# Gated-linear-attention state products moved from ScalarE to VectorE, with regrouped mixer work

**Profile.** The page is one execution under the profiler, slowest core; times in us unless marked ns, Lnnn a source line. Parts: engine busy times, 40 slices in busy tenths (PEclk is TensorE's granted clock), DMA queues, the critical chain, the costliest instruction groups (busy, mean ns, idle before and its releaser), DMA issues. The chain is left out here.

```text
span 1087.2 us, 24199 instructions
## 1 busy us (share of the span) xinstructions
PE 1068.5 (98%) x8956; PEld 1033.5 (95%) x8956; DVE 696.6 (64%) x1035; ACT 570.0 (52%) x967; POOL 272.3 (25%) x340
## 2 busy tenths in 40 slices
PE   6999999999999999999999999999999999999997
PEld 6999999998889999999999999998988899999997
DVE  5666644599775766654476666446999776666443
ACT  6544454576347644454465544545664675444542
POOL 3222220204413422221132222103053142222200
PEclk9999999999789999999999999999999999999999
DMA  7666577353626465656646666763535356655661
GB/s 272 203 191 176 174 219 245 102 173 91 204 78 196 140 194 177 189 151 204 180 125 206 182 180 187 230 184 118 175 110 183 90 189 211 186 179 173 179 184 50
DMA packets 63746, 186.92 MB, mean 172 GB/s; under 512 B 9514, under 2 KB 19762, under 8 KB 63538
## 3 DMA queue, kind: packets, MB, share of 16 engines
q1 hardware_dynamic: 63666, 185.81, 56.0%
HBM read 182.40 MB, written 3.38 MB: 171 GB/s over the span
## 5 line engine op out<-in xcount | busy, mean ns | idle before, releaser
L313 DVE TENSOR_TENSOR w_lo<-raw,w_hi 128x1024 fp32r<-128x1024 f32 (+1 forms) x316 | 410.6, 1304 | 328.2 <-ACT w_hi L303 328.0
L303 ACT ACTIVATE w_hi<-raw 128x1024 fp32r<-128x1024 f32 x336 | 343.0, 1026 | 270.6 <-PE ub L345 200.1
L343 PE MATMUL ub<-hg_hi,w_hi 128*128 128x264 f32 x960 | 280.5, 292 | 0.0
L344 PE MATMUL ub<-hg_lo,w_hi 128*128 128x264 f32 x960 | 276.2, 288 | 0.0
L345 PE MATMUL ub<-hg_hi,w_lo 128*128 128x264 f32 x960 | 275.9, 287 | 0.0
L343 PE MATMUL ub<-act_hi,w_hi 128*128 128x264 f32 x704 | 200.5, 285 | 0.0
L345 PE MATMUL ub<-act_hi,w_lo 128*128 128x264 f32 x704 | 200.0, 284 | 0.0
L344 PE MATMUL ub<-act_lo,w_hi 128*128 128x264 f32 x704 | 199.1, 283 | 0.0
L343 PE MATMUL quad<-hg_hi,w_hi 128*128 128x264 f32 x688 | 196.3, 285 | 0.0
L344 PE MATMUL quad<-hg_lo,w_hi 128*128 128x264 f32 x688 | 194.9, 283 | 0.0
L345 PE MATMUL quad<-hg_hi,w_lo 128*128 128x264 f32 x688 | 194.8, 283 | 0.0
(11 more groups left out here) (252 smaller groups left out, 1327.2 us busy)
## 6 DMA issues: line engine op xcount, KB each, us to landing
raw<-in_w_gu SPq DMA_DIRECT2D x176, 512.0 KB, 4.0
raw<-in_w_dn SPq DMA_DIRECT2D x64, 512.0 KB, 3.9
raw<-in_w_in SPq DMA_DIRECT2D x44, 512.0 KB, 3.8
raw<-in_w_dn SPq DMA_DIRECT2D x32, 384.0 KB, 3.6
raw<-in_w_out SPq DMA_DIRECT2D x16, 512.0 KB, 3.7
pages<-in_cache_k SPq DMA_DIRECT2D x32, 128.0 KB, 3.2
pages<-in_cache_v SPq DMA_DIRECT2D x32, 128.0 KB, 3.0
con<-in_con SPq DMA_DIRECT2D x1, 1448.0 KB
```

The costliest lines, as they stand in the source:

```text
L303: eng.activation(w_hi[:, slot, 0:w], raw[:, slot, 0:w], ACT.Copy).then_inc(*sig("hi_ready", reps))
L313: eng.tensor_tensor(w_lo[:, slot, 0:w], raw[:, slot, 0:w], w_hi[:, slot, 0:w].bitcast(F32), ALU.subtract)\
L343: eng.matmul(out, a_hi, x_hi[:, k0 + k, :], start=(first and k == 0), stop=False)
L344: eng.matmul(out, a_hi, x_lo[:, k0 + k, :], start=False, stop=False)
```

**Timings so far.**

| what | value |
|---|---|
| time, median of 3 runs | 1085.5 us (1084.28 to 1088.98) |
| the profiled execution's own time | 1088.98 us |
| its span | 1087.2 us |
| PE / DVE / ACT / POOL busy | 98% / 64% / 52% / 25% |
| mean granted TensorE clock | 0.989 |

**Computes.**

```python
h = x + 0.5 * post1(SwiGLU1(pre1(x)))
P = preM(h) @ w_in                       # 24 tiles: A | B | C | D
A = silu(layer_norm(causal_depthwise(val * sigmoid(gate), conv_w) + conv_b))
# B, one sample row: s is 32 x 64 per head
s = exp(log_a) * s + outer(k, v);  o = q @ s
# D: softmax(q k / 8 + forget bias) v over past pages and new rows
h = h + postM(concat(A, B, C, D) @ w_out)
h = h + 0.5 * post2(SwiGLU2(pre2(h)))
```

**Patch.** Four products of group B go from per-row ScalarE scalings to single VectorE operations with broadcast operands: `v_diag` (sixteen scalings, now two operations), the decay of the state `st` (eight, now one), `st_tmp` from the outer product (eight, now one) and `st_tmp` times q (eight, now one). The semaphore counts follow. Besides, the taps of the convolution are spread otherwise over the steps, the decode scores on TensorE go from after unit 14 to after unit 15, directly ahead of the outputs of group B, and the two softplus stages and the log-forget chain move to other steps.

```diff
--- before.py
+++ after.py
@@ -95,7 +95,7 @@
 STORES = 12
 WARM = 8
 POOLED = tuple(range(14, 24))
-TAPS = {12: (0, 4), 13: (4, 9), 15: (9, 15), 16: (15, 19), 17: (19, 23), 18: (23, 26), 19: (26, 29), 20: (29, 31)}
+TAPS = {12: (0, 2), 13: (2, 7), 15: (7, 12), 16: (12, 16), 17: (16, 20), 18: (20, 23), 19: (23, 27), 20: (27, 31)}
 
 INIT = {"split_done": RING, "unit_done": RING, "gu_read": 4, "y_scaled": 2, "silu_ready": 2, "act_ready": 2, "act_lo": 2,
         "hg_hi": 8, "h_sq": 8, "h_acc": 9, "hg_ready": 8, "y_acc": 1, "y_sum": 1, "stored": 3}
@@ -573,7 +573,7 @@
 
             def gla_updates(l):
 
-                after(l, b_vx=2 * TD, b_msk=7)
+                after(l, b_vx=2, b_msk=7)
                 for j in range(2):
                     mm = pe.matmul(mb[0][:, :], const("hvt", P * 2)[:, j * P:(j + 1) * P], v_diag[:, j * TD:(j + 1) * TD, :], start=j == 0, stop=j == 1)
                 mm.then_inc(*sig("b_vb"))
@@ -584,7 +584,7 @@
                 mm.then_inc(*sig("b_kv"))
 
             def gla_outputs(l):
-                after(l, b_S=3, b_kvd=TD, b_msk=7, b_qe=1)
+                after(l, b_S=3, b_kvd=1, b_msk=7, b_qe=1)
                 for c in (1, 0, 3, 2):
                     for j in range(2):
                         out = mb[c % 2][:, (c // 2 * 2 + j) * CH:(c // 2 * 2 + j + 1) * CH]
@@ -595,7 +595,7 @@
                             mm = pe.matmul(out[rows(i), :], vtok[rows(c % 2), c // 2, h * DV:(h + 1) * DV],
                                            scores[rows(c % 2), (c // 2 * H + h) * CH:(c // 2 * H + h + 1) * CH], start=c == 0, stop=True)
                 mm.then_inc(*sig("b_o"))
-                after(l, b_prod=TD)
+                after(l, b_prod=1)
                 for b in range(TD):
                     for i in range(2):
                         mm = pe.matmul(mb[2][rows(i), 2 * b:2 * b + 2], st_tmp[:, b, :], const("hv", H * DV)[:, i * DV::2 * DV], start=True, stop=True)
@@ -702,10 +702,9 @@
                     gla_tokens(l)
                 if n == 13:
                     gla_updates(l)
-                if n == 14:
+                if n == 15:
                     decode_scores(l, 0)
                     decode_scores(l, 1)
-                if n == 15:
                     gla_outputs(l)
                 if n == 17:
                     decode_new(l)
@@ -860,15 +859,15 @@
                 act.activation(lv[:, 2 + i % 2, :], lv[:, i % 2, :], ACT.Exp, scale=1 / GLA_TAU).then_inc(*sig("b_E"))
 
             def mix(l, n):
-                if n == 3:
+                if n == 4:
 
                     after(l, b_z=1)
                     softplus(l, soft[:, :], mb[2][:, 0:NT], par[:, PAR["ba"]:PAR["ba"] + 1], "b_sp")
-                if n == 7:
+                if n == 2:
 
                     after(l, proj=2)
                     softplus(l, lft[:, :], proj[0:H, FG, :], par[0:H, PAR["bf"]:PAR["bf"] + 1], "d_sp")
-                if n == 3:
+                if n == 4:
 
                     after(l, proj=3)
                     act.activation(proj[:, BQ, :], proj[:, BQ, :], ACT.Copy, scale=DK ** -0.5).then_inc(*sig("b_qs"))
@@ -885,38 +884,22 @@
                     act.activation(proj[:, AG:AG + 2, :], proj[:, AG:AG + 2, :], ACT.Sigmoid).then_inc(*sig("a_sg"))
                     act.activation(sg[:, :, :], proj[:, BG:BG + 2, :], ACT.Sigmoid).then_inc(*sig("b_sg"))
                     act.preload_act_table_set("natural_log_exp_and_others")
-                if n == 12:
-
-                    after(l, proj=12)
-                    for j in range(2):
-                        for b in range(TD):
-                            act.activation(v_diag[:, j * TD + b, :], const("lvm", CH), ACT.Copy, scale=proj[:, BV + j, TP + b:TP + b + 1])\
-                               .then_inc(*sig("b_vx"))
                 if n == 13:
 
                     after(l, b_vT=1)
                     act.activation(vtok[:, :, :].rearrange("p a b -> p (a b)"), mb[2][:, :], ACT.Copy).then_inc(*sig("b_vt"))
                     after(l, b_kdT=1)
                     act.activation(kdt[:, :, :].rearrange("p a b -> p (a b)"), mb[3][:, 0:TP], ACT.Copy).then_inc(*sig("b_kdt"))
-                    after(l, past=PAST)
-                    for b in range(TD):
-                        act.activation(st[:, b, :], st[:, b, :], ACT.Copy, scale=eb[:, TP + b:TP + b + 1]).then_inc(*sig("b_sde"))
                 if n == 14:
 
-                    after(l, b_vb=1)
-                    for b in range(TD):
-                        act.activation(st_tmp[:, b, :], mb[0][:, b * DV:(b + 1) * DV], ACT.Copy, scale=proj[:, BK, TP + b:TP + b + 1]).then_inc(*sig("b_kvd"))
                     after(l, proj=14, d_qz=1)
+                    for i in range(2):
+                        act.activation(qm[rows(i), i::2, :], proj[rows(i), DQ:DQ + 2, :], ACT.Copy).then_inc(*sig("d_qm"))
                     for j in range(2):
                         for i in range(2):
                             spots = qd[:, 258 * j + i:258 * j + i + 264].rearrange("p (u x) -> p u x", u=2)[:, :, 0:128:32]
                             act.activation(spots[rows(i)], proj[rows(i), DQ + j, TP:NT].rearrange("p (u v) -> p u v", u=2), ACT.Copy)\
                                .then_inc(*sig("d_qd"))
-                    after(l, b_sd=1)
-                    for b in range(TD):
-                        act.activation(st_tmp[:, b, :], st[:, b, :], ACT.Copy, scale=proj[:, BQ, TP + b:TP + b + 1]).then_inc(*sig("b_prod"))
-                    for i in range(2):
-                        act.activation(qm[rows(i), i::2, :], proj[rows(i), DQ:DQ + 2, :], ACT.Copy).then_inc(*sig("d_qm"))
                 if n == 16:
 
                     after(l, b_o=1)
@@ -1132,7 +1115,7 @@
                             dve.scalar_tensor_tensor(out, x, w, y, ALU.mult, ALU.add).then_inc(*sig("a_tap"))
 
             def mix(l, n):
-                if n == 9:
+                if n == 3:
 
                     after(l, d_sp=3, proj=2)
                     log_sigmoid(l, lf[:, :], proj[0:H, FG, :], par[0:H, PAR["bf"]:PAR["bf"] + 1], lft[:, :], "d_lf")
@@ -1162,24 +1145,36 @@
                     after(l, past=PAST)
                     dve.tensor_tensor(a_dec[:, :, :, TAPS_A - 1], proj[:, AV:AV + 2, TP:NT], proj[:, AG:AG + 2, TP:NT], ALU.mult)\
                        .then_inc(*sig("a_in"))
+                if n == 12:
+
+                    after(l, proj=12)
+                    for j in range(2):
+                        dve.tensor_tensor(v_diag[:, j * TD:(j + 1) * TD, :], proj[:, BV + j, TP:NT].unsqueeze(2).to_broadcast([P, TD, DV]),
+                                          const("lvm", CH).unsqueeze(1).to_broadcast([P, TD, CH]), ALU.mult).then_inc(*sig("b_vx"))
                 if n == 13:
 
-                    after(l, b_eb=1)
+                    after(l, past=PAST, b_eb=1)
+                    dve.tensor_tensor(st[:, :, :], st[:, :, :], eb[:, TP:NT].unsqueeze(2).to_broadcast([P, TD, DV]), ALU.mult).then_inc(*sig("b_sde"))
                     dve.tensor_tensor(qe[:, :], proj[:, BQ, 0:TP], eb[:, 0:TP], ALU.mult).then_inc(*sig("b_qe"))
                 if n == 14:
 
-                    after(l, b_kv=1)
+                    after(l, b_kv=1, b_vb=1)
                     for c in range(2):
                         dve.tensor_tensor(state[:, c::2, :], (ub[2], mb[1])[c][:, :].rearrange("p (g v) -> p g v", g=2),
                                           const("hv", H * DV).unsqueeze(1).to_broadcast([P, 2, H * DV]), ALU.mult).then_inc(*sig("b_kvm"))
+                    dve.tensor_tensor(st_tmp[:, :, :], mb[0][:, :].rearrange("p (b v) -> p b v", v=DV),
+                                      proj[:, BK, TP:NT].unsqueeze(2).to_broadcast([P, TD, DV]), ALU.mult).then_inc(*sig("b_kvd"))
                     after(l, b_kvm=2)
                     for c in range(1, 4):
                         if c > 1:
                             after(l, b_S=c - 1)
                         dve.scalar_tensor_tensor(state[:, c, :], state[:, c - 1, :], eb[:, (c + 1) * CH - 1:(c + 1) * CH], state[:, c, :],
                                                  ALU.mult, ALU.add).then_inc(*sig("b_S"))
-                    after(l, b_kvd=TD, b_sde=TD)
+                    after(l, b_kvd=1, b_sde=1)
                     dve.tensor_tensor(st[:, :, :], st[:, :, :], st_tmp[:, :, :], ALU.add).then_inc(*sig("b_sd"))
+                    after(l, b_sd=1)
+                    dve.tensor_tensor(st_tmp[:, :, :], st[:, :, :], proj[:, BQ, TP:NT].unsqueeze(2).to_broadcast([P, TD, DV]), ALU.mult)\
+                       .then_inc(*sig("b_prod"))
                 if n == 16:
 
                     after(l, proj=16)
@@ -1488,10 +1483,10 @@
     "d_dex": 1, "d_vt": 1, "d_ptd": 1, "b_rs": 4, "d_ex": 8, "ym_hi": 8, "a_sq": 1, "d_pt": 4, "a_rsd": 2,
     "d_y": 1, "a_y": 2, "split_done": 168, "par_ready": 1, "gu_read": 88, "z_ready": 24, "h_ready": 24,
```

(4 more changed lines are left out.)

**Estimate beforehand.** TensorE, busy for 98% of the span, sets the time. Waits of 0 to 3.4 us, about 1 us likeliest after the clock dips, gave 1086.5 us, range 1081 to 1091 us, no measurable change (chance 0.70).

**Effect.** The edit cost 0.77% of the run time.

The changed kernel took 1095.68 us (median of 6 runs, 1094.72 to 1097.52) beside 1085.51 us (6 runs, 1084.28 to 1090.40) for the kernel before. The ratio on record is 1.0077 with a 95% interval of 1.0061 to 1.0092, so slower by 0.77%. It rests on more runs of the changed kernel, 19 from 1093.02 to 1097.52 us; the two medians alone would give 1.0094. The profiled execution took 1094.53 us, and its span is 1092.7 us.

What follows compares the result with a forecast made beforehand.

Steps and rivals of the forecast that it cites:

- the decode scores: Now directly ahead of the output matmuls, two runs of small matmuls in one; a clock dip costs about 2.5 us.
- ScalarE's relief: 40 small scalings per layer, about 9.8 us, leave ScalarE; none lie on the path, as TensorE did not wait for them.
- the products on VectorE: Five broadcast products per layer at 0.68 us each add about 3.4 us to an engine full in this stretch.
- the taps that move: Three taps go from before the eighteenth tile to after it: 2.6 us per layer leave early and come back late.
- the low stretches: TensorE's clock dips behind runs of small matmuls and attention scores; expected to stay about as they are.
- the 2.58 us that were idle: VectorE's idle time ahead of an early eviction; it was to take the net 0.8 us added there for free.
- the late wait: At the matmul summing the convolution: 2.6 us come late, about 0.9 us is slack, up to 1.7 us waiting per layer.

**Why the prediction was wrong.**

**What it got right.** It said that TensorE sets the time, that ScalarE's relief is worth nothing, and that the end can only move by TensorE waiting or by its clock. All three held: ScalarE gave up about 19 us of busy time over the two layers (570.0 to 550.6 us) and the kernel became 0.77% slower.

**The step that failed.** It forecast no measurable change, 1086.5 us within 1081 to 1091 us, from a sum of three things: the products on VectorE, the taps that move, and the decode scores. The diff also moves the forget gate's softplus from step 7 to step 2 on ScalarE (step n is an engine's work after unit n of the weights), group B's softplus from step 3 to step 4, and the forget gate's chain from step 9 to step 3 on VectorE. These moves, four conditions in the diff that add no work, got no term at all. They are the main cause of the measured outcome. Alone, in the kernel before, they made it slower by 0.82% (0.61% to 1.02%, 1092.0 us); with them put back, the changed kernel went from 1.0077 to 1.0034 times the kernel before.

**What they cost, by the trace.** The softplus at step 2 needs tile 1, which VectorE had not evicted yet: ScalarE stood 1.62 us, and the rounding of unit 6, the weights of the seventh of the mixer's 24 tiles, went behind the softplus. VectorE stood 2.53 us for that rounding. Then came its own chain, 1.74 us ahead of the eviction of tile 3. The eviction of tile 4, which TensorE needs for unit 6, came 4.4 us later against the mixer's start. In the kernel before it had ended 0.9 us before TensorE needed it; now TensorE stood 3.17 us for it and 0.30 us ahead of the first scores. Behind the wait its clock was at the lower level of 1.2 GHz for some 3 us, which cost 1.7 us in the first layer and 1.5 us in the second. In two layers that is 6.9 us of waits and 3.2 us of clock; a wait of 0.6 us per layer at the forget gate's old place went away, so 8.9 us net, and 0.82% of 1085.5 us is 8.9 us. The agreement is closer than the sum can claim, since it leaves out the low stretches at other places, which come and go. A second estimate rests on the runs: each run's span times its granted clock is about what it would take at full clock. That is 1080.4 us for the moves alone and 1075.2 us for the kernel before in the same series, which makes 5.2 us of waiting; the clock took about 10.1 us and 6.7 us of the two spans, 3.4 us more.

**How the parts share it.** Moving the forget gate's softplus alone made the wait 1.8 us per layer; with group B's softplus late as well and the chain at its old place it was 2.4 us (in the changed kernel with VectorE's chain alone put back), with all three 3.2 us. Group B's softplus alone made none. The times of the single moves are less clear than their waits: 0.28% (-0.02% to 0.59%) for the first, with the clock at full speed behind the wait, and 0.06% (-0.32% to 0.45%) for group B's. By the estimate at full clock they are 3.5 us, beside 3.6 us of waits at unit 6, and 0.5 us.

**The products were priced too low.** The forecast took 0.68 us each, 3.4 us per layer, from one product of that size. They took 6.2 us: the two of the values 2.77 us together, the decay 1.11 us, the product with k 0.67 us and that with q 1.65 us. With 2.6 us of taps gone from the early stretch, 3.6 us and not 0.8 us were added there, more than the 2.58 us that were idle. The slow ones read both operands from SBUF and ran while GpSimd was splitting weights (793.87 to 799.91 us and 808.53 to 811.71 us); the one at 0.67 us, at 806.17 us, read PSUM and ran while GpSimd stood idle. The kernel before has rows that tell the two conditions apart, and they were not used, VectorE first, then GpSimd's splits:

```profile
788.67 1.77 DVE L1161 TENSOR_TENSOR a_pad<-proj 128x512 f32<-128x512 f32 x1
799.75 1.28 DVE L1173 TENSOR_TENSOR state<-quad,con 128x512 f32<-128x512 f32 x2
```

```profile
787.14 2.74 POOL L321 TENSOR_TENSOR w_lo<-raw,w_hi 128x512 fp32r<-128x512 f32 x2 [29.90 <-ACT w_hi L303]
799.46 2.54 POOL L321 TENSOR_TENSOR w_lo<-raw,w_hi 128x512 fp32r<-128x512 f32 x2 [1.10 <-ACT w_hi L303]
```

Beside a split, the product with two operands in SBUF took 1.77 us, and the two that read PSUM (L1173, one row for both) 0.68 us each. The row of 0.68 us that the forecast took has both operands in SBUF too, but GpSimd was idle then. The Trainium skill, in "GPSIMD Engine Reference", section 1 (Specifications), states that GpSimd's SBUF interfaces are shared with VectorE and contend with its instructions that have two SBUF inputs; by that rule these products contend with GpSimd's splits, and the rows agree (1.77 us beside a split, 0.68 us without one), but no run here moved GpSimd's work away.

**Where the rest of the loss is.** With the forget gate's order put back, 0.34% (0.12% to 0.55%) stays. TensorE's waits in that kernel are 1.1 us for the last taps, 1.6 us at the transposes (0.2 us in the kernel before) and 2.2 us for the norm of group B, in the two layers together. The first is the late wait of up to 1.7 us per layer that was forecast, in the right place; spreading the taps as before did not remove it (1.4 us in one layer). The second and the third were not forecast. The trace gives a chain for the third: the queue that loads the weights waits in order for the decode scores ahead of its loads of cached values, and its wait there grew from 24.7 to 30.5 us, ScalarE's waits for weights in the mixer from 2.0 to 26.0 us, and group B's square stands behind such a rounding on ScalarE. That this follows from putting the decode scores later was read from the traces; neither the scores nor the products were tried alone. The parts do not add up: 0.82% for the moves and 0.34% for the rest make 1.16%, and the whole measured 0.77%. A likely reason is luck in the runs of the kernel before: none of the six in that series falls below 1084 us, where 9 of 19 in another lay at 1078.3 to 1080.9 us. By the estimate at full clock the changed kernel comes to 1084.4 us, about 9 us above the kernel before, and the parts make 5.2 and 3.1 us.

**The clock.** The forecast had the low stretches stay about as they are. Those at the old places came and went: the mean granted clock of the first mixer was 0.90 in the profiled execution before and 0.97 after, that of the second 0.98 and 0.97. The first mixer before had a third low stretch, from 301 to 308 us at 0.51, that the forecast did not count. The new ones stood behind a wait that the forecast did not have.

**What to carry to other kernels.**

When work moves to an earlier step of an engine that works in order, price what it waits for there and what stands behind it: 1.5 us of softplus, moved without adding work, held up a rounding, then an eviction, then TensorE. Every move in a diff needs a term, the small conditions too; here they were worth more than the four products that the diff is mostly made of. And take the price of an instruction from a row with the same operands and the same neighbours on the other engines.

**What the runs showed of the hardware.**

A wait of TensorE can cost more than itself: with 3.2 us of standing ahead of unit 6 the granted clock was 0.50 to 0.51 for 3 us or more in both mixers, in the changed kernel and in the one with the moves alone. With 2.4 us it fell in one mixer of two, and with 1.8 us it stayed at 1.00 in both. The times of the kernel before fall into three groups: its 19 runs in one series lay at 1078.3 to 1080.9 us (9), 1084.0 to 1085.0 us (5) and 1088.2 to 1091.1 us (5). Each run's granted clock is on record, and it tells the groups apart: 0.996 to 0.999, 0.993, and 0.986 to 0.989. Span times granted clock lies at 1073.3 to 1075.7 us in all 19, so nearly all of their spread of 12.8 us is the clock's. Which stretches ran low in which run was not traced.
